# mLSTM output kept in PSUM, own queries rotated in place, table loaded first, 13 warming matmuls, 24 GpSimd tiles

### What does this kernel compute?

```python
h = rms_norm(x, g_mix)
q_a,k_a,v_a, q_m,k_m,v_m,o_m, i_m,f_m, g_a,g_m = split(h @ w_in)
y_attn = attention(rope(q_a), rope(k_a), v_a) @ w_branch_attn       # block-sparse, causal
hm = mlstm(silu(conv(q_m)), silu(conv(k_m)), v_m, i_m, f_m)         # num / max(|den|, exp(-m))
hm = rms_norm(hm, g_m) * sigmoid(o_m)                               # per head
y_mlstm = hm @ w_branch_mlstm
x = x + (sigmoid(g_a) * y_attn + sigmoid(g_m) * y_mlstm) @ w_out
u = conv(rms_norm(x, g_ffn) @ w_up);  x = x + (silu(gate) * up) @ w_down
out = rms_norm(x, g_final)
```

### Which lines change?

Three pieces are moved and three numbers set anew. The divided mLSTM output is written back into its PSUM bank instead of to `hm` in SBUF; the squares and the last product read it there, and the bank is freed after that product. The rotation writes the two sine products to SBUF and the two cosine products back into the PSUM bank, so that the subtraction and the addition read one operand of each; the bank is freed after them. ScalarE runs one small operation at the beginning, ahead of its first wait for data. There are 13 warming matmuls instead of 8; GpSimd has 24 weight tiles instead of 26, VectorE 38 instead of 36, and the places of all splits are new.

```diff
-WARM_UP = 8
+WARM_UP = 13
-BY_POOL = [7, 8, 9, 10, 11, 12, 13, 14, 15, 16, 17, 19, 21, 22, 23, 24, 29, 33, 34, 42, 46, 50, 51, 54, 55,
-            56]
+BY_POOL = [7, 8, 9, 10, 11, 12, 13, 15, 16, 18, 19, 21, 22, 30, 31, 32, 33, 43, 46, 50, 51, 54, 55, 57]
...
+            act.wait_ge(eps_ready, 1)
+            act.activation(dummy[:, 2:3], eps[:, :], ACT.Copy)
             act.wait_ge(par_loaded, 16)
...
-            act.wait_ge(eps_ready, 1)
             act.wait_ge(xt_loaded, 16)
...
-                        ins = act.activation(hm_sq_out[:, h * P:(h + 1) * P], hm[:, h * P:(h + 1) * P], ACT.Square,
+                        ins = act.activation(hm_sq_out[:, h * P:(h + 1) * P],
+                                             T(tag, 2, MD + 1)[0:NQ, h % 2, 0:MD], ACT.Square,
                                              accum_out=ssm[:, h:h + 1])
...
-                for j, (s, f) in enumerate(((0, cs), (1, sn), (1, cs), (0, sn))):
-                    ins = dve.scalar_tensor_tensor(m(j), v[:, :, s, :], scale, f, ALU.mult, ALU.mult)
-                ins.then_inc(freesem(tag), 1)
-                wait_freed(dve, tag)
+                for j in range(2):
+                    ins = dve.scalar_tensor_tensor(m(j), v[:, :, 1 - j, :], scale, sn, ALU.mult, ALU.mult)
+                link(ins)
+                for j in range(2):
+                    ins = dve.scalar_tensor_tensor(v[:, :, j, :], v[:, :, j, :], scale, cs, ALU.mult, ALU.mult)
+                link(ins)
                 q = qr[:, :].rearrange("p (h s c) -> p h s c", h=AH, s=2)
-                dve.tensor_tensor(q[:, :, 0, :], m(0), m(1), ALU.subtract)
-                dve.tensor_tensor(q[:, :, 1, :], m(2), m(3), ALU.add).then_inc(qr_ready, 1)
+                dve.tensor_tensor(q[:, :, 0, :], v[:, :, 0, :], m(0), ALU.subtract)
+                dve.tensor_tensor(q[:, :, 1, :], v[:, :, 1, :], m(1), ALU.add).then_inc(qr_ready, 1)
+                dve.wait_ge(qr_ready, 1)
+                dve.nop().then_inc(freesem(tag), 1)
...
-                    dve.tensor_tensor(hm[:, 256 * e:256 * e + 256].rearrange("p (h d) -> p h d", h=2), v[:, :, 0:MD],
+                    dve.tensor_tensor(v[:, :, 0:MD], v[:, :, 0:MD],
                                       dinv[:, :].unsqueeze(2).to_broadcast([NQ, 2, MD]), ALU.mult).then_inc(hm_raw, 1)
                     dve.wait_ge(hm_raw, e + 1)
-                    dve.nop().then_inc(freesem(tag), 1)
...
-                            ins = dve.scalar_tensor_tensor(hm[:, sl], hm[:, sl], y[:, h:h + 1], osig[:, sl], ALU.mult, ALU.mult)
+                            ins = dve.scalar_tensor_tensor(hm[:, sl], T(("num", h // 2), 2, MD + 1)[0:NQ, h % 2, 0:MD],
+                                                           y[:, h:h + 1], osig[:, sl], ALU.mult, ALU.mult)
                         ins.then_inc(hm_ready, 1)
+                        dve.wait_ge(hm_ready, 1)
+                        for n in range(2):
+                            dve.nop().then_inc(freesem(("num", n)), 1)
```

More of the change, by code:

```diff
@@ L157 @@
 FIRST_HALF, VALUES = LOAD_AT[(KV[-1], 0, 0)], LOAD_AT[(KV[-1], 0, 1)]
-BY_POOL = [7, 8, 9, 10, 11, 12, 13, 14, 15, 16, 17, 19, 21, 22, 23, 24, 29, 33, 34, 42, 46, 50, 51, 54, 55,
-            56]
+BY_POOL = [7, 8, 9, 10, 11, 12, 13, 15, 16, 18, 19, 21, 22, 30, 31, 32, 33, 43, 46, 50, 51, 54, 55, 57]
 BY_VECTOR = [n for n in range(len(LOADS)) if n not in BY_POOL]
[L167 to L172, removed]
+UPPER_AT = [11, 11, 12, 16, 18, 19, 23, 26, 37, 42, 42, 43, 50, 50, 51, 54, 55, 55, 60, 68, 68, 70, 81, 85, 86,
+            86, 86, 91, 91, 94, 95, 95, 100, 100, 101, 101, 102, 104, 105, 105, 106, 108, 114, 115, 119, 120,
+            123, 125, 131, 134, 135, 136, 144, 147, 147, 151, 157, 162, 162]
+LOWER_AT = [12, 14, 14, 17, 17, 26, 28, 36, 37, 41, 42, 51, 52, 60, 64, 66, 67, 69, 69, 75, 75, 82, 88, 90, 91,
+            95, 97, 98, 99, 100, 103, 104, 105, 107, 107, 107, 107, 107, 108, 112, 114, 115, 122, 122, 123,
+            123, 130, 133, 138, 139, 147, 148, 151, 165, 165, 165, 165, 165, 167]
 def tiles_at(place, at):
```

### What did one profiled run look like?

How to read it: one execution, slowest core, us unless ns; L and a number is a source line. 1 busy time by engine, 2 the same in 40 slices (tenths; PEclk the granted TensorE clock), 3 DMA queues, 4 the chain that set the end, 5 groups by cost and what they waited for, 6 DMA issues and landing times.

```text
span 313.1 us, 4615 instructions; the slowest of 8 cores (302.0 to 313.1 us)
## 1 busy us (share of the span) xinstructions
PE 279.9 (89%) x1337; PEld 193.7 (62%) x1337; DVE 214.1 (68%) x362; ACT 204.5 (65%) x288; POOL 132.7 (42%) x45
## 2 busy tenths in 40 slices
PE   4699987999899899993699999998999999996980
PEld 4586874886678786881355666654566666665750
DVE  0677489898746750869624139776799978876983
ACT  0750985735675962265066758657999997969933
POOL 1000020048843169919207970359205238698003
PEclk9999999999999999999599999999999999999796
DMA  5999840398603304968369957999999999998001
GB/s 106 355 349 264 355 152 0 106 324 285 226 2 134 133 4 145 306 222 277 125 193 331 360 195 230 249 378 317 339 323 341 350 331 334 352 353 371 3 0 34
DMA packets 11447, 72.41 MB, mean 231 GB/s; under 512 B 1557, under 2 KB 1685, under 8 KB 3231
## 3 DMA queue, kind: packets, MB, share of 16 engines
q1 hardware_dynamic: 10991, 72.01, 68.3%
q10 hardware_dynamic: 432, 0.11, 0.3%
HBM read 71.59 MB, written 0.26 MB: 230 GB/s over the span
## 4 chain that ended last, share of the span: by engine, by line
PE 40%; DVE 27%; issue 11%; ACT 9%; DMA 7%; SPq 2%; DVEq 1%; POOLq 1%; ACTq 0%; POOL 0%
PE ps L1330 9%; PE ps L1331 9%; PE ps L1335 9%; DMA x_own<-x_own 7%; DVE w_lo L513 6%; DVE hm L1163 3%; PE ps L1300 3%; DVE cv L1242 3%; PE ps L1301 2%; PE ps L1302 2%; ACT w_hi L618 2%; DVE cacc L1051 2%; PE ps L1342 2%; DVE qr L1027 2%; ACT ps L707 1%
## 5 line engine op out<-in xcount | busy, mean ns | idle before, releaser
L513 POOL TENSOR_TENSOR w_lo<-w_slot,w_hi 128x2048 fp32r<-128x2048 f32 x26 | 125.7, 4848 | 119.6 <-ACT w_hi L618 119.6
L618 ACT ACTIVATE w_hi<-w_slot 128x2048 fp32r<-128x2048 f32 x62 | 117.0, 1917 | 17.7 <-DMA w_slot<-w 8.5
L513 DVE TENSOR_TENSOR w_lo<-w_slot,w_hi 128x2048 fp32r<-128x2048 f32 x36 | 83.1, 2339 | 4.0 <-ACT w_hi L618 1.5
L1330 PE MATMUL ps<-w_hi,h_hi 128*66 128x512 f32 x136 | 55.1, 405 | 1.2 <-DVEq L1204 1.2
L1331 PE MATMUL ps<-w_lo,h_hi 128*66 128x512 f32 x136 | 54.5, 401 | 0.0
L1335 PE MATMUL ps<-w_hi,h_lo 128*66 128x512 f32 x136 | 37.2, 395 | 0.0
L1330 PEld LDWEIGHTS ps<-w_hi,h_hi 128*66 128x66 f32 x136 | 19.0, 140 | 13.1 <-issue 2.2
L1300 PE MATMUL ps<-hT_hi,w_hi 128*128 128x512 f32 x64 | 25.4, 397 | 1.5 <-ACT vm L671 1.1
L1335 PEld LDWEIGHTS ps<-w_hi,h_lo 128*66 128x66 f32 x136 | 18.6, 138 | 12.8 <-issue 0.6
L1331 PEld LDWEIGHTS ps<-w_lo,h_hi 128*66 128x66 f32 x136 | 19.0, 140 | 11.8 <-issue 0.6
L1302 PE MATMUL ps<-hT_hi,w_lo 128*128 128x512 f32 x64 | 25.3, 395 | 0.0
(11 more groups left out here) (269 smaller groups left out, 448.1 us busy)
## 6 DMA issues: line engine op xcount, KB each, us to landing
w_slot<-w SPq DMA_DIRECT2D x62, 1024.0 KB, 11.2
xt<-x_tok SPq DMA_DIRECT2D x1, 2048.0 KB, 21.8
x_win<-xT SPq DMA_DIRECT2D x4, 256.0 KB, 7.3
w_slot<-w SPq DMA_DIRECT2D x4, 256.0 KB, 7.6
x_win<-xT SPq DMA_DIRECT2D x1, 1024.0 KB, 12.2
wif<-w_if SPq DMA_DIRECT2D x1, 272.0 KB, 12.3
x_own<-x_own SPq DMA_DIRECT2D x1, 264.0 KB
x<-x_own SPq DMA_DIRECT2D x1, 264.0 KB
```

The lines of the kernel that those rows point to most:

```text
L513: eng.tensor_tensor(lo(n), raw(n), hi(n).bitcast(F32), ALU.subtract).then_inc(done, 1)
L618: act.activation(hi(n), raw(n), ACT.Copy).then_inc(hi_ready, 1)
L1330: pe.matmul(dst, hi(k), wh[:, k, :], start=first and k == 0, stop=False)
```

### How fast was the old version?

| | core 7, the slowest |
|---|---|
| TensorE busy | 279.9 us (89%) |
| VectorE busy | 214.1 us (68%) |
| ScalarE busy | 204.5 us (65%) |
| GpSimd busy | 132.7 us (42%), of it 125.7 on 26 weight tiles |
| VectorE's weight tiles (L513) | 36, mean 2339 ns |
| transfers' share, 190 to 220, 220 to 250, 250 to 280 us | 0.95, 1.01, 0.99 |
| granted TensorE clock, 150 to 160 us | 0.63 |
| core 0: TensorE waits for the lower gate weights (L926) | 1.6 us |

### Faster or slower?

Faster: a run takes 1.0% less time than it did.

The changed kernel takes 310.3 us (median of 20 runs, 308.46 to 314.57), the kernel before 314.75 us in as many runs: a ratio of 0.990, 95% interval 0.987 to 0.9925. It is about 1% faster, where 2.8% was forecast.

The account below looks back on a forecast made before the run. The prediction took TensorE to be held mid-kernel by VectorE, and VectorE by GpSimd. A core level of 303 us plus 1.6 outside the span gave 304.6, plus 2 for transfers: forecast 306.5 us, range 302.5 to 312.

Parts of the forecast that it names:

- What bounded the kernel before: Mid-kernel: TensorE held by VectorE, VectorE by GpSimd; L1027 took 4.79 us, L1163 9.83 us, TensorE idled 7.49 us.
- the level of four undisturbed cores: Whole kernel: cores where L1163 took 1.1 us ended at 302.0 to 303.8 us; 303 was taken for the slowest.
- 2 us for transfers: From 190 us on: transfers are always busy and all eight cores pull at once, priced at 2 us.
- The forecast's own way to no gain: Late weights: two tiles and new places make them wait, transfers take back the rest, ending at 317 us.
- The start: Kernel start: 1.28 us table load moves ahead of the data, warming covers more wait; worth at most 1 us.
- the two more VectorE tiles: From 190 us on: two more weight tiles on VectorE cost 2 x 2.34 us, partly hidden.
- 10.7 us off as forecast: Middle of the slowest core: 7.5 us idle time and 3.2 us cold clock both go, 10.7 us.

### Why was the prediction right in the mechanism and too high in the gain?

**What bounded the kernel before was read rightly.** On the slowest cores two VectorE operations with all operands in SBUF stood still while GpSimd worked through a weight tile: the rotation of the own queries (4.79 us instead of 0.41) and the output gate (9.83 us instead of 1.13). TensorE idled 7.49 us behind them and came back at half clock. With one operand in PSUM they take 0.41 and 1.12 us, on the slowest core too, and that wait is gone. The Trainium skill, page "SBUF — State Buffer", section "Who interferes with whom", says that a VectorE instruction with two SBUF inputs contends with a GpSimd instruction that reads SBUF, and that whichever issues second is blocked for the whole of the first. The traces agree: the held operations ended within 0.3 us of the end of GpSimd's tile (0.28 and 0.14 us behind it on the slowest core before).

Keeping the mLSTM output in PSUM was one of the two cures, and by the one trace of it the other was enough: with the rotation alone in the PSUM bank, the output gate took 1.1 us on all eight cores, still in SBUF.

**The step that failed is the one that took the level of four undisturbed cores for all eight.** The sum set the slowest core at about 303 us, where four cores of the kernel before had ended (302.0 to 303.8 us) on which no VectorE operation was held by GpSimd in the middle of the kernel (call that a meeting), plus 2 us for transfers. So it assumed that no other short operation on SBUF would meet GpSimd. The slowest core took 308.4 us, and the main cause of the small gain is that the change made a new meeting. Its new list has VectorE subtract weight tile 6 (2.29 us) ahead of the last part of the mLSTM gate rows instead of behind it. On four of eight cores an operation of 4x66 numbers, 0.2 us long, then fell under GpSimd's first tile and took about 4.5 us; on the slowest core TensorE waited 5.9 us for a bank and ran at half clock after it (0.59 granted from 84 to 90 us). Of two cores that began the gate projection 0.1 us apart, the one that met ended 4.5 us after the other (308.4 and 303.9 us). With that one place put back the kernel took 0.980 of the kernel before (0.973 to 0.987) instead of 0.990 (0.987 to 0.9925). Moved in the kernel before with only the mLSTM output and the rotation kept in PSUM, the same one place made all eight cores meet: the first attention score came 5.0 us later in the mean of the cores, and the ratio was 0.990 again. The times behind this are few (three with the place put back, and a fourth at 311.17 us, not in the ratio, in which one core alone ran late; two against one the other way), but the cores of the traces agree with them. The forecast's own way to no gain did name the new places, but as late weights and transfers, where the loss came at 64 us, between two engines.

**The start was judged rightly, but its spread was not priced.** The table load and the longer warming were put at 1 us at most; without them the changed kernel had the same ratio, 0.990. What was left out is when the first input lands: between 14.5 and 23.5 us on the eight cores of one execution after. In that profile two cores without a meeting, with their last input at 22.7 and 23.5 us, ended as late as the slowest (308.3 and 308.4 us). So in that one execution the chip would have been no faster without the meeting. It showed with the old start as well (307.1 us on one core, its last input at 22.6 us). Why the input lands so unevenly, and how often it sets the slowest core, was not settled; it puts a floor under what removing a meeting can bring.

**Two smaller terms were too large.** The fear that eight cores would slow each other's transfers once none is held up was priced at 2 us. From the first attention score to the end, a core without a meeting took 158.9 to 159.0 us before, 158.8 to 159.0 with only the mLSTM output and the rotation kept in PSUM, and 159.4 to 159.6 after the change: 0.7 us longer at most, and the two PSUM pieces have no share in it. Nor has the start: with the old one, seven of eight cores took 159.5 or 159.6 us. That leaves the new tiles and places, so the two more VectorE tiles, 4.7 us of work, cost at most that much in this stretch; what they cost ahead of it was not separated.

**With the meeting gone, the time came near the forecast, in part by luck.** Then the kernel took 306.1 to 308.0 us, where 306.5 was forecast. But the 2 us in that sum stood for transfers, which took 0.7 us at most, and the late input was not in it.

**The sum again.** From the 313.1 us of the slowest core before: 10.7 us off as forecast, 4.5 us back for the new meeting, 0.6 us for the last stretch, makes 307.5 us; the slowest core's span was 308.4. The remaining 0.9 us is not accounted for; the last input of this core landed 1.0 us later (19.3 us against 18.3), which may be part of it.

### What carries over to other kernels?

When a list of places is set anew, look for every short VectorE operation between SBUF and SBUF on the path, not only the ones that the change treats, and note how far each stands from GpSimd's next long tile: margins of 0.76 and 0.16 us decided 4.5 us here. Giving such an operation a PSUM operand took it out of the lottery; moving work in front of one put it in. On several cores, compare core with core in one execution before comparing kernels: cores that differ only in the meeting show its price directly.

### What did the runs show of the hardware?

- The price of a meeting went with GpSimd's tile and not with the size of VectorE's operation: 4x66 numbers lost 4.4 us, 66x256 numbers lost 4.4 us, each beside a tile of some 4.6 us.
- A VectorE operation with a single SBUF operand was held as well: 4x66 numbers times a constant took 4.57 us instead of 0.18. One that began 0.16 us ahead of the tile took its usual 0.22 us.
- It goes both ways: on four cores of one trace GpSimd's tile began with 0.9 to 1.1 us of VectorE's scan still to go and took 5.36 to 5.58 us; on three it began with 0.24 us to go or less and took 4.62 to 4.68. On the last core scan and tile began 0.02 us apart, and the scan was held (5.73 us).
- An early meeting can make the next one: with the rotation alone taken out of the way, the output gate met no tile on any core of one trace, though it still worked in SBUF.
- The last part of the same program's first input landed up to 9 us apart on the cores of one execution (14.5 to 23.5 us), and from the first attention score on these cores were equal within 0.2 us.
